# Two reorderings in an eight-core decoder layer: ScalarE's order of copies and squares, and the slots in which eight weight tiles are loaded

## What was changed

ScalarE walks a second list, `FRONT_ACT`. It has the entries of `FRONT`, but every `norm` stands behind the entry that follows it, unless that entry is a `pg` of the same columns. TensorE, VectorE and GpSimd keep `FRONT`. In the last stage of the first part GpSimd issues one weight load in each of the slots 1 to 7, in place of two in each of the slots 1 to 4, and the eighth behind the stage, ahead of the last two `gate` calls.

```diff
+    FRONT_ACT, held = [], []
+    for w in FRONT:
+        if w[0] == "norm":
+            held.append(w)
+        elif w[0] == "pg" and any(bi == w[2] for _, _, bi in held):
+            FRONT_ACT += held + [w]
+            held = []
+        else:
+            FRONT_ACT += [w] + held
+            held = []
...
         e.wait_ge(*act_step("lna"))
-        for kind, i, bi in FRONT:
+        for kind, i, bi in FRONT_ACT:
             t0, nn = FMB[bi]
             if kind == "out":
                 squared(1, i, bi, PF.emptied("out", i, bi))
...
-                if st == 8 and 0 < c < 5:
-                    load_ring(2 * c - 2)
-                    load_ring(2 * c - 1)
+                if st == 8 and c:
+                    load_ring(c - 1)
+        load_ring(7)
         gate(7, 7)
         gate(7, 8)
```

## The program it belongs to

```python
def hybrid_layer(x, p, S_ret, C, n, m, pos0, w_in, ..., w_out, ln1_g, ln1_b,
                 w_ff1, w_ff2, w_pe, w_pe_gate, ln2_g, ln2_b):
    proj = jnp.einsum('btd,de->bte', x, w_in).astype(F32)
    ...                                    # ret_o: 4 retention heads, m_o: 4 mLSTM heads
    mix = jnp.einsum('bte,ed->btd', jnp.concatenate([ret_o, m_o], axis=-1).astype(x.dtype), w_out)
    x1 = layer_norm(DEEPNORM_ALPHA * x + mix, ln1_g, ln1_b)

    ff = jnp.einsum('btf,fd->btd', jnp.square(jax.nn.relu(jnp.einsum('btd,df->btf', x1, w_ff1))), w_ff2)
    pe = jnp.einsum('btp,pd->btd', p, w_pe) * jax.nn.sigmoid(jnp.einsum('btd,de->bte', x1, w_pe_gate))
    x2 = layer_norm(DEEPNORM_ALPHA * x1 + ff + pe, ln2_g, ln2_b)
    return x2, S_new, C_new, n_new, m_new
```

## The kernel as it stood

| | before |
|---|---|
| time, median of 3 runs | 2318.16 us |
| lowest run | 2315.6 us |
| the profiled execution's own time | 2319.05 us |
| its span (slowest core; all: 2301.1 to 2316.6) | 2316.6 us |
| TensorE busy | 2133.7 us (92%) |
| VectorE busy | 1006.7 us (43%) |
| ScalarE busy | 578.7 us (25%) |
| GpSimd busy | 239.6 us (10%) |
| the loads of `w_out_t`, 16, on GpSimd's queue | 512.0 KB each, 11.6 us from issue to landing |
| the state loads `st_C`, 64, on SyncE's queue | 256.0 KB each, 3.0 us |
| the state stores `C_s`, 64, on ScalarE's queue | 256.0 KB each, 2.5 us |

### Profiler output for the unedited kernel

How to read it: one execution, slowest core, us unless ns; L and a number is a source line. 1 busy time by engine, 2 the same in 40 slices (tenths; PEclk the granted TensorE clock), 3 DMA queues, 4 the chain that set the end, 5 groups by cost and what they waited for, 6 DMA issues and landing times.

```text
span 2316.6 us, 42388 instructions; the slowest of 8 cores (2301.1 to 2316.6 us)
## 1 busy us (share of the span) xinstructions
PE 2133.7 (92%) x14658; PEld 1389.0 (60%) x14658; DVE 1006.7 (43%) x2394; ACT 578.7 (25%) x1294; POOL 239.6 (10%) x414
## 2 busy tenths in 40 slices
PE   5899999999899998965997999999999999999895
PEld 2454576666566666642664666666666666666564
DVE  1241125556545454554576532333333333232378
ACT  0001002542434535353234211100101010101135
POOL 2220021121200000011000100000000000000100
PEclk9999999999899999965999999999999999999997
DMA  9576454663745556248922544444444444444513
GB/s 166 87 106 94 80 108 107 166 145 106 165 124 142 138 123 155 83 118 211 183 36 41 101 70 77 73 74 74 76 76 78 73 73 74 76 76 78 101 41 108
DMA packets 119950, 236.34 MB, mean 102 GB/s; under 512 B 10274, under 2 KB 90274, under 8 KB 112194
## 3 DMA queue, kind: packets, MB, share of 16 engines
q0 software_dynamic: 38016, 144.40, 37.1%
q1 hardware_dynamic: 46914, 55.68, 8.4%
q10 hardware_dynamic: 34816, 33.56, 4.2%
HBM read 333.75 MB, written 44.24 MB: 163 GB/s over the span
## 4 chain that ended last, share of the span: by engine, by line
PE 82%; DVE 6%; issue 5%; ACT 3%; DMA 3%; ACTq 1%; DVEq 0%; POOL 0%; another core or an unknown queue 0%; POOLq 0%; SPq 0%
PE ps L632 19%; PE ps L641 15%; PE ps L379 10%; PE ps L423 9%; PE ps L417 9%; PE ps L593 4%; PE ps L618 3%; PE ps L656 2%; PE ps L653 2%; PE ps L510 1%; PE ps L498 1%; DMA C_s<-arena 1%; DMA arena<-xt_pre 1%; DVE arena L942 1%; DVE arena L1118 1%
## 5 line engine op out<-in xcount | busy, mean ns | idle before, releaser
L632 PE MATMUL ps<-arena 128*128 128x384 bf16 (+1 forms) x3072 | 452.6, 310 | 0.0
L632 PEld LDWEIGHTS ps<-arena 128*128 128x128 bf16 x3072 | 300.6, 98 | 150.8
L641 PE MATMUL ps<-arena 128*128 128x384 bf16 (+1 forms) x2304 | 339.5, 310 | 3.0 <-issue 3.0
L641 PEld LDWEIGHTS ps<-arena 128*128 128x128 bf16 x2304 | 225.0, 98 | 117.5 <-issue 4.6
L423 PE MATMUL ps<-arena 128*128 128x256 bf16 (+1 forms) x2304 | 289.5, 282 | 2.4 <-issue 2.3
L1382 ACT ACTIVATE arena<-ps 128x384 f32<-128x384 f32 (+1 forms) x192 | 88.2, 459 | 706.0 <-PE ps L632 706.0
L379 PE MATMUL ps<-arena 128*128 128x512 bf16 x1024 | 228.9, 386 | 29.4 <-DMA arena<-xt_pre 24.4
L423 PEld LDWEIGHTS ps<-arena 128*128 128x128 bf16 (+1 forms) x2304 | 223.2, 100 | 53.4 <-issue 17.8
L1152 DVE TENSOR_TENSOR arena<-arena 128x384 bf16<-128x384 f32 (+1 forms) x192 | 99.8, 520 | 354.0 <-ACT arena L1382 354.0
L417 PE MATMUL ps<-arena 128*128 128x384 bf16 (+1 forms) x1536 | 239.6, 311 | 0.1
L1165 DVE TENSOR_TENSOR arena<-arena,ps 128x384 f32<-128x384 f32 (+1 forms) x288 | 148.4, 515 | 200.7 <-PE ps L641 159.1
(11 more groups left out here) (185 smaller groups left out, 2027.3 us busy)
## 6 DMA issues: line engine op xcount, KB each, us to landing
arena<-w_ff_t POOLq DMA_DIRECT2D x128, 512.0 KB, 6.2
arena<-w_in_t POOLq DMA_DIRECT2D x48, 1024.0 KB, 10.4
arena<-st_ret SPq DMA_DIRECT2D x64, 256.0 KB, 4.0
retS_s<-arena ACTq DMA_DIRECT2D x64, 256.0 KB, 3.4
arena<-st_C SPq DMA_DIRECT2D x64, 256.0 KB, 3.0
C_s<-arena ACTq DMA_DIRECT2D x64, 256.0 KB, 2.5
arena<-xt_own SPq DMA_DIRECT2D x8, 1040.0 KB, 23.2
arena<-w_out_t POOLq DMA_DIRECT2D x16, 512.0 KB, 11.6
```

The source lines that it names most:

```text
L632: ins = e.matmul(PF.t[b][:, 0:nn], W[:, kt, :], X1T[:, kt, t0:t0 + nn], start=(kt == 0), stop=(kt == 15))
L641: ins = e.matmul(PF.t[b][:, 0:nn], W[:, fl, (dt % 2) * 128:(dt % 2) * 128 + 128], HT[:, s % 2, fl, t0:t0 + nn], start=(fl == 0), stop=(fl ...
```

## On the chip

The kernel now needs 0.85% less time.

| | before | after |
|---|---|---|
| time, median of 4 runs | 2317.2 us | 2295.53 us (2293.97 to 2299.38) |
| ratio to before | | 0.9915, 95% interval 0.9903 to 0.9927 |
| span of the slowest core | 2316.6 us | 2293.4 us |

The kernel is faster by 0.85%, some 20 us.

The account below looks back on a forecast made before the run. The prediction took TensorE to bound the kernel, though it waits in both places where the change acts. Sum: 2318 - 11 (embeddings) - 8 (last stage) = 2299 us, between 2289 and 2310.

Parts of the forecast that it names:

- the terms of the forecast's sum: Gains subtracted from 2318 us: 11 us in the gated embeddings and 8 us in the last stage.
- the mechanism: Gated embeddings: sigmoid ahead of copies lets ScalarE serve the next bank while VectorE normalises, opening their 4.09 us ring.
- 11 forecast: Gated embeddings: 11 of the 13.0 us that TensorE waits for banks emptied by ScalarE's sigmoid come back.
- The forecast's 3.1 us: Gated embeddings: TensorE's own work per round, some 3.1 us, from a 4.09 us round with about 1.0 us idle.
- Among the output tiles the order gives nothing: Output tiles: VectorE is full by itself, so ScalarE's new order gives nothing.
- 8 forecast: Last stage: 8 of TensorE's 15.4 us wait for the state update are won, 5 from late loads, 3 from idle DMA.
- spreading the loads does not lessen the bytes: Last stage: a 7.5 us slot with 1 MB of states and a 0.5 MB load still asks for about 200 GB/s.
- the two loads that come behind the last state load: Last stage: two weight loads, 1 MB, now fall behind the last state load, winning 5 us.
- idle DMA time: Last stage, after 1060 us: the DMA engines, 0.81 busy, have an idle fifth whose use wins 3 us.
- PSUM banks would cover a later residual: After the last stage: late loads push the residual's load back by some 5 us, but eight banks cover that.
- The slower time that the forecast held against itself: State transfers delayed 4 us in each of seven slots (28 us, not 15.4), late residual eating the embeddings' gain: 2331 us.

## Review

### Why the time came out as forecast, with one reason right and one wrong

The forecast was 2299 us, 19 less than before; measured were 2295.53 us, some 20 less (ratio 0.9915, interval 0.9903 to 0.9927). The main cause is the place of ScalarE's sigmoid: with the new order alone the ratio was 0.994 (0.992 to 0.9959), and the gated embeddings took 131.3 us in place of 145.7. Of the terms of the forecast's sum one was too small by 4 us and one too large by 1, and 0.6 us were given back where it had nothing; that the total came so near is in part luck.

**The embeddings: the mechanism was right, the term too small (11 forecast, 15.0 measured).** The forecast took the 13.0 us that TensorE waited for banks and supposed that 11 come back. ScalarE before, in order of time; the bracket is the idle time ahead of the instruction and what ended it:

```profile
1256.97 1.12 ACT L1369 ACTIVATE arena<-arena 128x272 bf16<-128x272 f32 x2 [2.60 <-DVE arena L1121]
1257.99 0.47 ACT L1375 ACTIVATE arena<-ps 128x384 f32<-128x384 f32 x1
```

And VectorE before:

```profile
1258.63 0.55 DVE L1143 TENSOR_TENSOR arena<-arena,ps 128x384 f32<-128x384 f32 x1 [1.41 <-ACT arena L1375]
```

ScalarE idles 2.60 us for VectorE's normalisation, copies, and only then reads a bank that TensorE filled long before (this sigmoid is the seventh, and the matmuls of the seventh bank began at 1241.17 us); VectorE idles 1.41 us for that sigmoid. Both are idle, each in the other's time: a ring, not a full engine. Both engines after, ScalarE first:

```profile
1241.27 1.12 ACT L1380 ACTIVATE arena<-arena 128x272 bf16<-128x272 f32 x2 [1.10 <-DVE arena L1132]
1242.29 0.47 ACT L1386 ACTIVATE arena<-ps 128x384 f32<-128x384 f32 x1
```

```profile
1238.85 0.54 DVE L1154 TENSOR_TENSOR arena<-arena,ps 128x384 f32<-128x384 f32 x1
...
1241.44 0.55 DVE L1154 TENSOR_TENSOR arena<-arena,ps 128x384 f32<-128x384 f32 x1
```

The sigmoid on ScalarE (L1386) still stands behind copies in time, but it is now that of the following bank, done before VectorE asks for it. In these rounds VectorE no longer idles; its round is 2.59 us (1241.44 - 1238.85), less than TensorE's 2.92, so TensorE sets the pace. The forecast's 3.1 us for TensorE's own work in a round was too long, since the idle time in a row counts from a modelled end of the matmuls before it. From start to start a settled round fell from 4.09 to 2.92 us, 1.17 each, where the row of waits shows some 1.0. The eleven rounds in which TensorE waited before run from the first of these starts to the second:

```profile
1236.32 2.76 PE L618 MATMUL ps<-arena 128*128 128x384 bf16 x16
...
1283.26 2.23 PE L618 MATMUL ps<-arena 128*128 128x272 bf16 x16 [1.11 <-ACT arena L1375]
```

That is 46.94 us; the same eleven rounds took 32.18 us after (1226.85 to 1259.03), and the 14.8 us between them are nearly all of the 15.0. Across a stretch, the distance between starts is the surer measure: 145.3 to 145.9 us before and 130.6 to 130.7 us after, over all cores.

The Trainium skill ("Trainium Architecture — The Big Picture", section "Inside one NeuronCore") says that each engine has its own instruction stream and meets the others only through semaphores. These traces agree: with nothing changed but the order of copies and sigmoids in ScalarE's stream, TensorE's eleven waits of 13.0 us are gone.

**Among the output tiles the order gives nothing, as forecast.** With the new order in that part alone the ratio was 1.0002 (0.9989 to 1.0016), and the row of 13.0 us stood unchanged.

**The last stage: the size was near (8 forecast, 7.0 measured), the reason was wrong.** The forecast said that spreading the loads does not lessen the bytes, and that what is won is the two loads that come behind the last state load, and idle DMA time. The step that failed is that one: it counted bytes, and not how long a single state buffer waits. That 8 and 7.0 lie so near is luck. With those two loads moved behind the stage and the other six kept in pairs, the stage took 77.3 us, so the late loads are worth 1.7 of the 7.0 us (up to 3.7, since the stage with the old loads took 79.0 to 81.0 us in three profiles), and the kernel was no faster (ratio 1.0002); the other 5.3 come from one load in a slot in place of two. The idle DMA time was not won either: the DMA engines' busy share rose from 0.81 to 0.89 between 1060 and 1076 us, but fell from 0.98 to 0.83 between 1030 and 1060 us. The chain that ended last before, its DMA pieces of 1026 to 1078 us (start us, us, what), shows why:

```profile
1030.37 15.63 DMA C_s<-arena
1046.12 11.04 DMA arena<-st_C
...
1061.96 9.32 DMA C_s<-arena
1071.39 4.50 DMA arena<-st_C
```

And after, of 1020 to 1078 us:

```profile
1025.32 8.72 DMA C_s<-arena
1034.16 6.19 DMA arena<-st_C
...
1041.34 9.38 DMA C_s<-arena
1050.84 6.32 DMA arena<-st_C
...
1058.14 6.75 DMA C_s<-arena
1065.01 8.43 DMA arena<-st_C
```

A state buffer comes round every fourth update, so its store and the next load are hidden as long as they take no longer than the computing of four updates. In these rounds that is 12.3 to 15.8 us, an estimate: the time from a buffer's update to its next one, less VectorE's waits for state loads in it. Under the pairs one round trip took 26.7 us (15.63 + 11.04) and the next only 13.8. VectorE's waits in the first:

```profile
1040.26 0.75 DVE L942 SCALAR_TENSOR_TENSOR arena<-arena,ps 128x512 f32<-128x512 f32 x1 [2.12 <-DMA arena<-st_C]
1047.57 0.75 DVE L942 SCALAR_TENSOR_TENSOR arena<-arena,ps 128x512 f32<-128x512 f32 x1 [3.42 <-DMA arena<-st_C]
1057.33 0.75 DVE L942 SCALAR_TENSOR_TENSOR arena<-arena,ps 128x512 f32<-128x512 f32 x1 [7.36 <-DMA arena<-st_C]
```

That is 12.9 us; the second cost 2.2 and won nothing back. Under single loads the round trips took 14.9, 15.7 and 15.2 us, all closer to what four buffers can hide, and VectorE waited 0.2, 4.2 and 4.0 us in them. As means of the cores, VectorE's waits for state loads were 12.7 us before, 10.7 us with six loads in pairs and two late, and 6.7 us after the whole change, while the DMA rate stayed at 199 to 204 GB/s.

The Trainium skill ("DMA: Bandwidth & Descriptors", section "Issuing engines are not separate DMA queues") says that DMAs issued from ScalarE, SyncE and GpSimd run on the same 16 DMA engines and interleave there. This trace agrees: a 256 KB store on ScalarE's queue, 2.5 us in the median over the kernel, took 15.63 us beside pairs of loads from GpSimd's queue.

**What the forecast missed: a part is given back by the loads that come next.** It supposed that PSUM banks would cover a later residual. They did, as far as the profiles show no wait for it, but GpSimd issues the ninth and later output weights only after the last piece of the residual, and the stage now ends sooner with loads still under way. On one core (core 0) the ninth was issued 22.1 us after the start of the output projection before (1086.5 to 1108.56), and 35.5 us after it with the new slots alone (1079.1 to 1114.63). With the new slots alone TensorE waited 1.5 to 4.2 us for those weights on every core of one profile, and up to 3.3 us on three cores of another; in the whole change it was 0.9 and 0.7 us on two cores. The output projection was 0.6 to 3.2 us longer in these three profiles. With two loads late and the other six in pairs it was 2.5 us longer, with such waits on seven cores, so late loads alone are enough to bring it about. How it comes to differ so much from run to run is open. Over more runs it is small: the mean span of a core in nine runs with the new slots alone was 5.7 us below that in eleven runs of before (2303.3 and 2309.0 us), of the 7 us by which the stage is shorter.

The slower time that the forecast held against itself, state transfers delayed in every slot, was half seen: the median of a state load rose from 4.5 to 6.4 us. But the longest fell from 11.8 to 8.9 us, and VectorE's waits for state loads with it, so it cost nothing on the whole.

### What to carry to other kernels

When two engines each wait for the other once in a round and neither is full, look at the program order of the one in between: the instruction that frees the bottleneck's buffer must stand ahead of those that wait for the slow partner. When bulk loads share the DMA engines with a ring of small buffers, compare the longest store-and-load round trip with the time that the ring can hide, and not the sum of bytes with the bandwidth; an even spacing may raise the median and still win. Ask of every transfer that is pushed later what waits behind it.

### What the runs showed of the hardware that was not expected

At a DMA rate within 3% (199 and 204 GB/s), 512 KB loads issued one in a slot in place of two raised the median landing of 256 KB state loads from 4.5 to 6.4 us and lowered the longest from 11.8 to 8.9 us (over all cores, from 10.4 to 17.5 us down to 7.1 to 10.3), and that trade was worth most of 7 us.
